# A raw-weight buffer, merged weight splits and moved square sums in the MLP's down stage

### What does this kernel compute?

```python
x = x + (jax.nn.sigmoid(ga) * a_out + jax.nn.sigmoid(gb) * b_out) @ w_o
x = x + jnp.square(jax.nn.relu(_rms_norm(x, g_mlp) @ w_up)) @ w_down
x = x + jax.nn.sigmoid(_rms_norm(x, g_ple) @ w_ple_gate) * (pe @ w_ple_in)
```

### Which lines change?

- The down stage's two raw buffers both lie in the place of the even up units' raw weights, so the load of unit 17 waits for unit 14 (not 15) to be split. The gate's first weight block is loaded into a place of its own, `gt_raw`, in the old place of the odd buffer.
- Going down, a unit's seven splits become four: pieces 1+2, 5+6, 7+4 and 3. Their slots are fixed: 1, 2, 5 and 6 have one place each, and 7, 4 and 3 alternate between even and odd units.
- The sums of raw weights for unit 16 move from VectorE to GpSimd.
- Five additions of the gate norm's squares move from GpSimd, after the last unit, to VectorE, between the residual additions of the last two units.

```diff
+        self.splits = []
         for n, (r, m) in enumerate(self.order):
+            if r < NPAIR:
+                self.splits.append((r, (m,)))
+            elif m in (1, 6, 7):
+                self.splits.append((r, {1: (1, 2), 6: (5, 6), 7: (7, 4)}[m]))
+                if m == 7:
+                    self.splits.append((r, (3,)))
+        self.slot, self.split_at, self.free, holder, count = {}, {}, [], [-1] * 8, 0
+        for x, (r, ms) in enumerate(self.splits):
+            free = -1
+            for m in ms:
+                if r < NPAIR:
+                    slot = count % 4
+                    count += 1
+                    places = [2 * slot, 2 * slot + 1]
+                else:
+                    late = 4 + 2 * (r % 2)
+                    slot = {1: 0, 2: 1, 5: 2, 6: 3, 7: late, 4: late + 1, 3: 10 - late}[m]
+                    places = [slot]
+                self.slot[r, m], self.split_at[r, m] = slot, x
+                free = max([free] + [holder[y] for y in places])
+                for y in places:
+                    holder[y] = self.at[r, m]
+            self.free.append(free + 1)
...
-    dn_raw = [placed(f"dn_raw{y}", at, [P, 4, 2, P]) for y, at in enumerate((ring_at + 4096, g_at))]
+    dn_raw = [placed(f"dn_raw{y}", at, [P, 4, 2, P]) for y, at in enumerate((ring_at + 4096, ring_at))]
+    gt_raw = placed("gt_raw", g_at, [P, KD, P])
...
+            elif r == NPAIR + 1:
+                sp.wait_ge(S["wlo_p"], U.all_split(NPAIR - 2))
+                for h in "ab":
+                    sp.wait_ge(*since("raw1" + h, 16 * (NPAIR // 2)))
             else:
-                sp.wait_ge(S["wlo_p"], U.done(r - 2, 4))
+                sp.wait_ge(S["wlo_p"], U.all_split(r - 2))
...
-                if m == 5 and 1 <= r < NPAIR:
+                if m == 5 and 1 <= r < NPAIR - 1:
                     load_unit(r + 2)
+                    if r == NPAIR - 2:
+                        load_unit(NPAIR + 1)
...
-        def piece_lo(n):
-            src, hi, lo = piece(n)
-            pool.wait_ge(S["whi_p"], n + 1)
+        def piece_lo(x):
+            src, hi, lo = split_of(x)
+            pool.wait_ge(S["whi_p"], x + 1)
             pool.tensor_tensor(lo, src, hi.bitcast(F32), ALU.subtract).then_inc(S["wlo_p"], 1)
...
-                for x in U.pieces_after.get(n, ()):
+                for x in U.splits_after.get(n, ()):
                     piece_lo(x)
-                    of, product = U.order[x]
-                    if product == 2 and of > NPAIR:
+                    of, products = U.splits[x]
+                    if 2 in products and of >= NPAIR:
                         last_weight_sum(of)
-                    elif product == 5 and NPAIR <= of < NU - 1:
+                    elif products == (3,) and NPAIR <= of < NU - 1 or (of, products) == (NPAIR - 1, (5,)):
                         weight_sums(of + 1)
...
             split_lo(block["gt", 0])
-            for x in range(1, 6):
-                add_gate_squares(x)
...
+        squares_at = {(NU - 2, 2): 1, (NU - 2, 5): 2, (NU - 1, 2): 3, (NU - 1, 5): 4, (NU - 1, 4): 5}
...
-                    if r == NPAIR - 1:
-                        last_weight_sum(r + 1)
...
-                    elif m == 5:
+                    elif m == 5 and r < NPAIR - 1:
                         weight_sums(r + 1)
...
+                if (r, m) in squares_at:
+                    add_gate_squares(squares_at[r, m])
```

More of the change, by code:

```diff
@@ L1392, in __init__, with split, all_split @@
         assert len(self.order) == NPIECE
-        self.slot, self.free, holder, count = [], [], [-1] * 8, [0, 0]
+        self.splits = []
         for n, (r, m) in enumerate(self.order):
[L1395 to L1403, removed]
+            if r < NPAIR:
[21 more added lines that the diff above has]
+            self.free.append(free + 1)
+        self.splits_after = {}
         at = -1
-        for n in range(4, NPIECE):
-            at = max(at, self.free[n] - 1)
-            self.pieces_after.setdefault(at, []).append(n)
+        for x in range(4, len(self.splits)):
+            at = max(at, self.free[x] - 1)
+            self.splits_after.setdefault(at, []).append(x)
     def done(self, r, m):
         return self.at[r, m] + 1
+    def split(self, r, m):
+        return self.split_at[r, m] + 1
+    def all_split(self, r):
+        return max(self.split(r, m) for m in range(1, 8))
     def block(self, r):
@@ L1601, in weights, with raw_weights @@
         return w_hi[:, b % 2], w_lo[:, b % 2]
+    def raw_weights(b):
+        return gt_raw if b == block["gt", 0] else w_raw[:, b % 2]
     def chain(r, m):
@@ L1611, in sums, with piece, split_of @@
         return up_sum if r < NPAIR else dn_sum
-    def piece(n):
-        r, m = U.order[n]
-        src = sums(r)[:, m - 5] if m in (5, 6) else raw(r)[:, {1: 0, 2: 1, 7: 2, 4: 3, 3: 1}[m]]
+    def piece(r, m):
         hi, lo = (up_hi, up_lo) if r < NPAIR else (dn_hi, dn_lo)
-        return src, hi[:, U.slot[n]], lo[:, U.slot[n]]
+        return hi[:, U.slot[r, m]], lo[:, U.slot[r, m]]
+    def split_of(x):
+        r, ms = U.splits[x]
+        src, at = (sums(r), ms[0] - 5) if ms[0] in (5, 6) else (raw(r), {1: 0, 2: 1, 7: 2, 4: 3, 3: 1}[ms[0]])
+        y, n = U.slot[r, ms[0]], len(ms)
+        hi, lo = (up_hi, up_lo) if r < NPAIR else (dn_hi, dn_lo)
+        return src[:, at:at + n], hi[:, y:y + n], lo[:, y:y + n]
     def staged(r):
@@ L1654, in load_w @@
             name, m, nk = R.sources[b - NQ]
-            sp.dma_start(w_raw[:, b % 2, 0:nk], a["w_" + name][m].rearrange("p (k c) -> p k c", k=nk)).then_inc(S[f"w{b % 2}_loaded"], 16)
+            sp.dma_start(raw_weights(b)[:, 0:nk], a["w_" + name][m].rearrange("p (k c) -> p k c", k=nk)).then_inc(S[f"w{b % 2}_loaded"], 16)
         def load_lru(m):
@@ L1736, in feed @@
                     store_hidden(r - 1, 0)
-                elif m == 7 and 1 <= r < NPAIR:
+                elif m == (6 if r == NPAIR - 1 else 7) and 1 <= r < NPAIR:
                     store_hidden(r - 1, 1)
@@ L1749, in feed @@
                         load_hidden(c // 7, c % 7)
+            sp.wait_ge(S["wlo_p"], U.all_split(NPAIR - 1))
             load_w(block["gt", 0])
-            sp.wait_ge(S["wlo_p"], U.done(NU - 2, 4))
+            sp.wait_ge(S["wlo_p"], U.all_split(NU - 2))
             load_w(block["gt", 1])
@@ L1843, in strip @@
             n = U.at[r, m]
-            whi, wlo = piece(n)[1:]
+            whi, wlo = piece(r, m)
             o, j = OPERAND[m], [k for _, k in HORDER].index(m)
@@ L1848, in strip @@
             out = chain(r, m)
-            pe.wait_ge(S["wlo_p"], n + 1)
+            pe.wait_ge(S["wlo_p"], U.split(r, m))
             if n == 0:
@@ L1930, in split_hi @@
                 act.wait_ge(*since("relu", 3 * NPAIR))
-                act.wait_ge(S["wlo_p"], U.done(NPAIR - 1, 4))
+                act.wait_ge(S["wlo_p"], U.all_split(NPAIR - 1))
             elif b == block["gt", 1]:
@@ L1934, in split_hi @@
             act.wait_ge(S[f"w{s}_loaded"], 16 * (b // 2 + 1))
-            act.activation(weights(b)[0][:, 0:nk], w_raw[:, s, 0:nk], ACT.Copy).then_inc(S["whi"], 1)
+            act.activation(weights(b)[0][:, 0:nk], raw_weights(b)[:, 0:nk], ACT.Copy).then_inc(S["whi"], 1)
         def conv_rows(m):
@@ L2042, in operand_hi, with piece_hi @@
             act.activation(oh[o][:, k], src, ACT.Copy).then_inc(S["op_hi"], 1)
-        def piece_hi(n):
-            r, m = U.order[n]
-            src, hi, lo = piece(n)
-            if n < 4:
-                act.wait_ge(S["mm"], done("wo", KD - 2 + n // 2))
-            else:
-                act.wait_ge(S["strip"], U.free[n])
-            if m in (1, 2, 4):
+        def piece_hi(x):
+            r, ms = U.splits[x]
+            m = max(ms)
+            src, hi, lo = split_of(x)
+            if x < 4:
+                act.wait_ge(S["mm"], done("wo", KD - 2 + x // 2))
+            else:
+                act.wait_ge(S["strip"], U.free[x])
+            if ms == (7, 4):
+                act.wait_ge(*since(f"raw{r % 2}b", 16 * (r // 2 + 1)))
+                act.wait_ge(*since("wsum", 4 * r + 3))
+            elif m in (1, 2, 4):
                 act.wait_ge(*since(f"raw{r % 2}{'b' if m == 4 else 'a'}", 16 * (r // 2 + 1)))
@@ L2245, in split_lo @@
         def split_lo(b):
-            s, nk = b % 2, R.sources[b - NQ][2]
+            nk = R.sources[b - NQ][2]
             pool.wait_ge(S["whi"], b + 1)
             whi, wlo = weights(b)
-            pool.tensor_tensor(wlo[:, 0:nk], w_raw[:, s, 0:nk], whi[:, 0:nk].bitcast(F32), ALU.subtract).then_inc(S["wlo"], 1)
+            pool.tensor_tensor(wlo[:, 0:nk], raw_weights(b)[:, 0:nk], whi[:, 0:nk].bitcast(F32), ALU.subtract).then_inc(S["wlo"], 1)
         def add_squares(m):
@@ L2273, in weight_sums @@
                 pool.wait_ge(*since(f"raw{r % 2}{h}", 16 * (r // 2 + 1)))
-            pool.wait_ge(S["wlo_p"], U.done(r - 1, 5))
+            pool.wait_ge(S["wlo_p"], U.split(r - 1, 5))
```

(6 more changed lines are left out.)

### Where does the old version spend its time?

How to read it: one execution, slowest core, us unless ns; L and a number is a source line. 1 busy time by engine, 2 the same in 40 slices (tenths; PEclk the granted TensorE clock), 3 DMA queues, 4 the chain that set the end, 5 groups by cost and what they waited for, 6 DMA issues and landing times.

```text
span 2064.4 us, 35460 instructions
## 1 busy us (share of the span) xinstructions
PE 2006.8 (97%) x14076; PEld 1958.6 (95%) x14076; DVE 1186.2 (57%) x1811; ACT 893.7 (43%) x1617; POOL 783.7 (38%) x619
## 2 busy tenths in 40 slices
PE   8999999999999999999999999999999899999998
PEld 6999999999989999999999999999999799999998
DVE  7444665665664523777611435666667677777654
ACT  6454444445443234666512135343444544444531
POOL 0111111111111222222212135455554899999830
PEclk9999999999999999999999999999999999999999
DMA  8125344344344411111111233334344654444132
GB/s 295 44 81 183 126 148 166 100 162 144 100 169 147 138 50 62 48 45 47 34 50 41 73 124 108 132 126 163 131 156 163 225 163 156 148 144 146 64 132 84
DMA packets 99817, 248.52 MB, mean 120 GB/s; under 512 B 22827, under 2 KB 35479, under 8 KB 97571
## 3 DMA queue, kind: packets, MB, share of 16 engines
q1 hardware_dynamic: 99652, 246.25, 35.4%
HBM read 193.70 MB, written 54.87 MB: 120 GB/s over the span
## 4 chain that ended last, share of the span: by engine, by line
PE 80%; POOL 7%; DVE 5%; ACT 3%; DMA 3%; issue 2%; SPq 0%; POOLq 0%; ACTq 0%; DVEq 0%
PE ps L1819 27%; PE ps L1873 23%; PE ps L1231 22%; POOL dn_lo L2267 4%; PE ps L1310 2%; PE ps L1269 1%; DMA dn_raw<-w_ds 1%; DVE probs_bc L1090 1%; PE ps L1301 1%; DMA pe_dram<-pe_stage 1%; PE ps L1285 1%; POOL dn_raw L2285 1%; POOL dn_raw L2279 1%; PE ps L1900 1%; POOL dn_sum L2278 1%
## 5 line engine op out<-in xcount | busy, mean ns | idle before, releaser
L1231 PE MATMUL ps<-act_lo,w_hi 128*128 128x352 f32 x1056 | 351.5, 333 | 2.8 <-ACT pe_stage L313 2.5
L1231 PE MATMUL ps<-act_hi,w_lo 128*128 128x352 f32 x1056 | 340.2, 322 | 0.0
L1231 PE MATMUL ps<-act_hi,w_hi 128*128 128x352 f32 x1056 | 339.6, 322 | 0.0
L805 POOL TENSOR_TENSOR w_lo<-w_raw,w_hi 128x1024 fp32r<-128x1024 f32 (+1 forms) x44 | 104.8, 2382 | 578.8 <-ACT w_hi L831 578.8
L2249 POOL TENSOR_TENSOR w_lo<-w_raw,w_hi 128x1024 fp32r<-128x1024 f32 (+1 forms) x54 | 133.4, 2470 | 380.0 <-ACT w_hi L1935 380.0
L1231 PEld LDWEIGHTS ps<-act_lo,w_hi 128*128 128x128 f32 x1056 | 198.9, 188 | 5.6 <-ACT pe_stage L313 2.8
L1231 PEld LDWEIGHTS ps<-act_hi,w_hi 128*128 128x128 f32 x1056 | 199.7, 189 | 0.1
L1231 PEld LDWEIGHTS ps<-act_hi,w_lo 128*128 128x128 f32 x1056 | 198.8, 188 | 0.0
L1873 PE MATMUL ps<-op_lo,dn_hi 128*128 128x264 f32 x896 | 185.0, 288 | 13.9 <-POOL dn_lo L2267 6.9
L1873 PE MATMUL ps<-op_lo,up_hi 128*128 128x264 f32 x896 | 183.9, 287 | 5.2 <-issue 3.9
L2420 DVE TENSOR_TENSOR x_res<-x_res,ps 128x528 f32<-128x528 f32 x208 | 141.6, 699 | 76.4 <-PE ps L1873 75.3
(11 more groups left out here) (322 smaller groups left out, 4346.7 us busy)
## 6 DMA issues: line engine op xcount, KB each, us to landing
hid_raw<-hid_dram SPq DMA_DIRECT2D x56, 528.0 KB, 4.0
w_raw<-w_qkv SPq DMA_DIRECT2D x36, 512.0 KB, 4.9
hid_dram<-hid_stage SPq DMA_DIRECT2D x16, 1056.0 KB, 5.0
probs_bc<-probs_dram SPq DMA_DIRECT2D x8, 2048.0 KB, 9.2
up_raw<-w_us SPq DMA_DIRECT2D x32, 512.0 KB, 6.5
dn_raw<-w_ds SPq DMA_DIRECT2D x64, 256.0 KB, 3.9
hid_dram<-hid_stage SPq DMA_DIRECT2D x16, 792.0 KB, 3.5
kcache<-kc SPq DMA_DIRECT2D x16, 512.0 KB, 5.9
```

The source lines that it names most:

```text
L805: pool.tensor_tensor(w_lo[:, b % 2, 0:nk], w_raw[:, b % 2, 0:nk], w_hi[:, b % 2, 0:nk].bitcast(F32), ALU.subtract).then_inc(S["wlo"], 1)
L1231: ins = pe.matmul(pj[c][:, 0:CH], w[:, b % 2, k], x[:, k, c * CH:(c + 1) * CH], start=k == 0 and x is act_lo, stop=k == KD - 1 and w is w_lo)
```

### How fast was the old version?

| | |
|---|---|
| median of 3 runs | 2065.71 us (2064.9 to 2065.95) |
| profiled execution, its own time | 2066.15 us |
| its span | 2064.4 us |
| TensorE matmul, busy | 2006.8 us (97%) |
| VectorE, busy | 1186.2 us (57%) |
| ScalarE, busy | 893.7 us (43%) |
| GpSimd, busy | 783.7 us (38%); 0.8 to 0.9 of most slices in the down stage |
| strips going up | about 1271 to 1610 us |
| strips going down | about 1602 to 1957 us |

### What happened to the run time?

Run time stayed within half a per cent, up by 0.44%.

The kernel became slower: 2075.24 us, median of 5 runs (2073.25 to 2076.78), against 2065.42 us before in the same comparison (2064.15 to 2065.95). The ratio is 1.0044, with a 95% interval of 1.0033 to 1.0055. The profiled execution took 2075.24 us, its span is 2073.4 us.

What follows compares the result with a forecast made beforehand. TensorE was taken to bound the down stage. Regaining 11 us at its start, less 1.5 for added waits, plus 0.5 from the squares, gave 10 us off: 2056 us, 8 times in 10 between 2046 and 2065.

Steps and rivals of the forecast that it cites:

- TensorE sets the time, and loses it in few places: Down stage: TensorE bounds it, losing about 13 us at the start and only 2.8 us idle over 1720 to 1920 us.
- Late weights cost most of the 13 us at the start, and 11 come back: Start of the down stage: the second unit's late weights cost TensorE time; loading about one up unit earlier regains 11 us.
- A merged subtraction takes about 1.3 us, and a stretch beside VectorE uses up the slack of the single places; I allow 1.5 us more: GpSimd's down-stage splits: 512 columns take about 1.3 us; waits for pieces total 6 us instead of about 4.5.
- The squares on VectorE change the end by half a microsecond: End of the down stage: moving the gate norm's squares to VectorE gains about 0.5 us.
- The slower side as the prediction told it: Down stage: stretches cost 0.8 us in nearly every of 32 units, 25 against 13 us regained, some 2076 us; slower 0.11.

### Why was the prediction wrong?

**The main cause.** The merged splits made the kernel slower. With seven single splits in place of four, and all else of the change kept, it took 2063.76 us, 0.9981 times the kernel before (0.9971 to 0.9990); with the merged ones 2075.24 us, 1.0044 times (1.0033 to 1.0055). In the profiled spans that is 2073.4 - 2063.9 = 9.5 us. VectorE adds the strips' products to the residual, in 208 additions in the down stage: 3.6 us are lost up to the 191st of these additions, 5.9 us from there to the last, and nothing behind it.

**How.** At the end of a strip 3, GpSimd now does the 7+4 and the 3 split back to back, and in the last units VectorE's `h_lo`, the low half of the gate product's input, starts there. It takes 1.31 us alone. It took 2.41 us beside the two merged subtractions, and the next one 3.54 us beside the 1024-column subtraction of the gate's weights, which followed at once and kept its 2.40 us. That one is not merged; in the kernel before it came up 0.56 us behind an `h_lo`, and GpSimd waited instead. So VectorE lost 1.1 us beside the merged pair, and 2.2 us more by what it then ran into. That the place in VectorE's order matters was shown with the squares on GpSimd: `h_lo` moved into GpSimd's pauses brought 2075.91 us down to 2069.65. With single splits the burst stands in the same place and delays VectorE by 0.32 us in place of 1.09. That this is for their length is argued, not shown alone, since a merged split also waits for both of its pieces' places. The residual additions behind `h_lo` come late, TensorE waits 7.04 us in the last 26 us of the stage (4.00 us with the merging undone), and then runs for a while at the lower clock, granted 0.50 from 1960 to 1965 us. With the merging undone it was granted 1.00 from 1940 to 1965 us. The Trainium skill, on the page "SBUF — State Buffer", section "Who interferes with whom", says that a VectorE instruction with two SBUF inputs contends with a GpSimd instruction that reads SBUF, and that issue order decides who blocks. The trace agrees on the first, by the 2.41 and 3.54 us and by additions with one input in PSUM, which kept 0.70 us. It agrees on the order where the starts lie apart; the `h_lo` of 3.54 us is recorded 0.03 us ahead of the subtraction that went before it.

In the middle of the stage merging costs its 3.6 us in two other ways. Three of TensorE's waits for a late addition take 1.05, 1.07 and 1.06 us where single splits have 0.99, 0.31 and 0.29; at the second and third an addition on VectorE took 2.08 and 2.09 us beside the merged pair, 1.30 and 1.33 beside single splits. And in seventeen units strip 1 starts only when its merged 1+2 subtraction ends, and loses some 0.25 us each time.

**"TensorE sets the time, and loses it in few places":** right before; after, it also loses a little in most units.

**"Late weights cost most of the 13 us at the start, and 11 come back":** this step failed. With the earlier load alone the kernel took 2066.26 us against 2066.4 (0.9998, 0.9989 to 1.0008), and the waits of 1.53, 3.94 and 2.21 us stood where 1.61, 3.92 and 2.21 us had stood. The load was issued 21 us earlier, but GpSimd's first sum of that unit began at 1614.41 in place of 1614.89 us: it stood behind VectorE's last sum for the unit ahead. And the longest wait, 3.92 us, ended with ScalarE's copy of an accumulator (1620.38 to 1620.97 us, TensorE at 1621.07), which stood behind its squaring of the last hidden values, and so behind the up stage's ReLU on VectorE. The profile called that wait "issue", and I gave it to the weights without looking at the engine whose result TensorE needed next. The whole change, which also takes the four sums off VectorE, won at most 2 us there (13th addition at 1664.0 in place of 1666.0 us, 17th at 1669.6 in place of 1670.1), and executions of the same code differ there by as much.

**"A merged subtraction takes about 1.3 us, and a stretch beside VectorE uses up the slack of the single places; I allow 1.5 us more":** the 1.3 us was right (1.295 us at the median). The 1.5 us were mis-sized: merging cost 9.5 us. I reckoned only how late a stretched GpSimd would make the pieces. TensorE's listed waits for `dn_lo` were at most 0.92 us, and the small stalls at strip 1 some 4 us in sum, in place of 4.3 us of listed waits for them in the middle of the kernel before. What I left out is the other side of the same turn, VectorE made late by GpSimd, which owes TensorE an addition every 1.46 us; that is where the end was lost. From the 13th to the 191st addition the change took 268.0 us, 2.2 us more than the kernel before and 3.6 us more than with single splits.

**"The squares on VectorE change the end by half a microsecond":** mis-sized when alone, where the kernel took 2070.25 us, 3.9 us more. In the change it made no difference that can be told: 2075.91 us with the squares back on GpSimd, 2075.24 without. Their 1.25 us also stand in VectorE's line before a residual addition, but GpSimd, freed of them, no longer stretches the last `h_lo`.

**The slower side as the prediction told it**, a stretch in nearly every unit and 2076 us, hit the time by luck and not the place: from the 191st addition on 9.1 us were lost, and before that no more than the start had won.

Open: why single splits in the new places beat the kernel before, by 2.6 to 4 us, of which 1.4 us lie between the 13th and the 191st addition. The buffer alone does nothing, so it is the places, the order of the splits, the sums on GpSimd or the last store of hidden values, which the whole change issues one strip earlier; no run tells these apart.

### What carries over to other kernels?

Before two GpSimd instructions are merged to save a fixed cost, look at what VectorE does beside them: a VectorE instruction with two SBUF inputs may wait for a whole one, as the 1.31 us `h_lo` did, so the shorter piece can be the cheaper one though GpSimd is busier for it (170 us in place of 159 over 200 us of the middle). When TensorE's wait is called "issue", find the instruction that it needed next in the other engines' timelines before pricing a cure, and check that it ended just before the wait did. An engine with much idle time, as VectorE here, still sets the pace if it owes the busiest engine one small operation per step.

### What did the runs show of the hardware?

- In these runs VectorE and GpSimd took turns by whole instructions where both read two SBUF operands, and neither was always first: GpSimd's 2.40 us stayed whole beside an `h_lo` of 3.54 us, and in another run GpSimd's subtraction of 0.74 us took 1.75 beside an `h_lo` of 1.63.
- A wait of 3.89 us cost TensorE more than itself: in the 5 us windows from 1955 and 1960 us the granted clock was 0.70 and 0.50, the latter 1.2 GHz, the lower of the two levels, and a strip took 2.98 us in place of 1.46. With single splits, and waits of 1.46, 1.60 and 0.94 us at the same place, it stayed at 1.00.
